# Seven block products for eight in the output products of two layers

### What does this kernel compute?

```python
# first block, D_MODEL = BRANCH = 2048, 512 tokens
y = (o.astype(z.dtype) * jax.nn.silu(z)) @ w_out
x = x + rmsnorm(y, g_post[i])
...
# second block, two layers; mem has 256 rows
for l in range(DEPTH_2):
    h = rmsnorm_2(x, pre_norm_g[l])
    ...
    mem_n = rmsnorm_2(mem, mem_norm_g[l])
    m_out = memory_attention(q_mem.reshape(b, s, MEM_HEADS, MEM_HEAD_DIM), mem_n, w_mk[l], w_mv[l])
    y = jnp.concatenate([a_out, c_out, m_out], axis=-1) * jax.nn.silu(gate)
    o = y @ w_o[l]
    x = x + rmsnorm_2(o, post_norm_g[l])
```

### What was edited?

The change takes the output products ahead of both latent layers, in chunk pairs 2 to 6 (output tiles 4 to 13). Input tiles 0 to 7 are multiplied as before, 48 matmuls of 512 columns a pair (`half_product`). Input tiles 8 to 15 are taken as a two by two block product over odd and even input tiles, the two output tiles of the pair, and the two halves of the tokens, with seven block products (the Winograd form of Strassen's scheme), each of 12 matmuls of 256 columns: 84 matmuls of 256 columns in place of 48 of 512. GpSimd forms the sums of activation blocks (16 operations of 128 by 256, once for each product) and of weight blocks (four of 128 by 512 a pair); their high and low parts are made in units of 512 columns; VectorE copies the partial products out of PSUM (seven copies a pair), GpSimd combines them (five additions a pair), and VectorE adds them to the accumulator. The weights are laid out for this on the host. The loads of the output chunks and the matmul loop are unrolled. The load, norm and split of the memory rows move behind pair 6, to the last two chunks, and the first memory values wait for two pieces of `m_lo`, not for all eight. The evaluation of the rope angles is spread over the pairs.

```diff
+    SU, TW, TILES = 512, 2048, S // 2
+    Q0, Q1 = 2, KT // 2 - 2
+    NP = Q1 - Q0 + 1
+    M_FIRST = (2, 3, 0, 1, 4, 5, 6, 7)
...
-        h_hi, h_lo = sb("h_hi", KT * S, F32R), sb("h_lo", KT * S, F32R)
+        h_all = sb("h_all", 2 * KT * S, F32R)
+        h_hi, h_lo = h_all[:, 0:KT * S], h_all[:, KT * S:2 * KT * S]
...
-                with sp.Fori(2, MEMORY // 2) as i:
-                    for p in range(2):
-                        load2(p, i, 2)
+                for p in range(4, KT):
+                    load2(WO + p)
+                load2(MEMORY, width=MW[0])
+                sp.wait_ge(chunk_done, pair_of(l, Q1)[0].n + 1)
+                for n in range(4):
+                    part = tile(M_FIRST[2 * n] // 2, 2 * S)
+                    sp.dma_start(m_raw[:, part], memT[:, part]).then_inc(m_in[n], 16)
+                load2(MEMORY + 1, width=MW[1])
                 for n, width in enumerate(MW):
-                    load2(MEMORY + n, width=width)
+                    if n >= 2:
+                        load2(MEMORY + n, width=width)
...
+            def turned_sums(l, m):
+                b11, b12, b21, b22 = (g[:, (2 * KT // 2 + 4 * m + x) * TILES:(2 * KT // 2 + 4 * m + x + 1) * TILES] for x in range(4))
+                t1, t2, t3, t4 = (t_part(t_raw, m)[:, x, 1, :] for x in range(4))
+                done = (l * 4 + m) * 4
+                pool.tensor_tensor(t1, b12, b11, ALU.subtract).then_inc(t_sum, 1)
+                pool.tensor_tensor(t3, b22, b12, ALU.subtract).then_inc(t_sum, 1)
+                pool.wait_ge(t_sum, done + 2)
+                pool.tensor_tensor(t2, b22, t1, ALU.subtract).then_inc(t_sum, 1)
+                pool.wait_ge(t_sum, done + 3)
+                pool.tensor_tensor(t4, b21, t2, ALU.subtract).then_inc(t_sum, 1)
...
+            def weight_sums(l, q):
+                c, d, no = pair_of(l, q)
+                w, s2, s1 = raw[c.slot], s_two[:, 0:SU], s_two[:, SU:2 * SU]
+                pool.wait_ge(loaded[c.slot], (c.uses + 1) * 16)
+                if q > Q0:
+                    pool.wait_ge(unit_lo, (no - 1) * 6 + 4)
+                pool.tensor_tensor(s1, w[:, A21], w[:, A22], ALU.add).then_inc(s_sum, 1)
+                pool.wait_ge(s_sum, no * 4 + 1)
+                pool.tensor_tensor(s2, s1, w[:, A11], ALU.subtract).then_inc(s_sum, 1)
+                pool.tensor_tensor(w[:, A21], w[:, A11], w[:, A21], ALU.subtract).then_inc(s_sum, 1)

+            def last_weight_sum(l, q):
+                c, d, no = pair_of(l, q)
+                w = raw[c.slot]
+                pool.wait_ge(s_sum, no * 4 + 3)
+                pool.wait_ge(unit_lo, no * 6 + 3)
+                pool.tensor_tensor(w[:, A11], w[:, A12], s_two[:, 0:SU], ALU.subtract).then_inc(s_sum, 1)
...
-                add_squares(sqacc, sq_no(l, POSTN), KT)
+                pool.wait_ge(chunk_done, chunk2(l, WO + 1).n + 1)
+                for m in range(4):
+                    turned_sums(l, m)
+                add_first_squares(sqacc, sq_no(l, POSTN))
+                weight_sums(l, Q0)
+                for t in (2, 3):
+                    add_square(sqacc, t + sq_no(l, POSTN), t % 2)
...
+            def block_product(c, bank_, unit, src, first, last):
+                for m in range(4):
+                    both = src(m)
+                    w = slice(unit.start + m * P, unit.start + (m + 1) * P)
+                    to, high_, low_ = bank(bank_, TILES), hi[c.slot][:, w], lo[c.slot][:, w]
+                    pe.matmul(to, high_, both[:, 0, :], start=first and m == 0, stop=False, skip_group_check=True)
+                    pe.matmul(to, high_, both[:, 1, :], start=False, stop=False, skip_group_check=True)
+                    ins = pe.matmul(to, low_, both[:, 0, :], start=False, stop=last and m == 3, skip_group_check=True)
+                return ins
...
+            def out_pair(l, q):
+                c, d, no = pair_of(l, q)
+                pe.wait_ge(unit_lo, no * 6 + 3)
+                if q > Q0:
+                    pe.wait_ge(folded, no * 7 - 2)
+                block_product(c, 1, UNIT[0], y_block(0, 0), True, False).then_inc(product_done, 1)
+                pe.wait_ge(unit_lo, no * 6 + 4)
+                pe.wait_ge(t_low, l * 4 + 4)
+                if q > Q0:
+                    pe.wait_ge(folded, no * 7)
+                block_product(c, 2, UNIT[1], t_block(1), True, False).then_inc(product_done, 1)
+                block_product(c, 3, UNIT[2], t_block(0), True, False).then_inc(product_done, 1)
+                pe.wait_ge(half_lo, no + 1)
+                pe.wait_ge(evacuated[c.slot], c.accs)
+                half_product(d, 0, acc[c.slot][:, :]).then_inc(half_done, 1)
+                pe.wait_ge(folded, no * 7 + 2)
+                block_product(c, 2, UNIT[3], t_block(2), False, False).then_inc(product_done, 1)
+                pe.wait_ge(unit_lo, no * 6 + 6)
+                pe.wait_ge(folded, no * 7 + 3)
+                block_product(c, 1, UNIT[2], y_block(1, 0), False, True).then_inc(product_done, 1)
+                block_product(c, 3, UNIT[0], y_block(1, 1), False, True).then_inc(product_done, 1)
+                pe.wait_ge(lo_done, c.n + 1)
+                pe.wait_ge(folded, no * 7 + 4)
+                block_product(c, 2, UNIT[1], t_block(3), False, True).then_inc(chunk_done, 1)
+                pe.wait_ge(lo_done, d.n + 1)
+                pe.wait_ge(evacuated[d.slot], d.accs)
+                half_product(d, 1, acc[d.slot][:, :]).then_inc(chunk_done, 1)
...
             def out_product(l):
-                with pe.Fori(1, KT // 2) as i:
-                    for p in range(2):
-                        features(chunk2(l, WO + p, i, 2), h_hi, h_lo)
+                for t in (2, 3):
+                    features(chunk2(l, WO + t), h_hi, h_lo)
+                for q in range(Q0, Q1 + 1):
+                    out_pair(l, q)
+                for t in (KT - 2, KT - 1):
+                    features(chunk2(l, WO + t), h_hi, h_lo)
...
-                pe.wait_ge(m_done, l * ODD + ODD)
+                pe.wait_ge(m_done, l * ODD + 2)
                 memory_values(1)
                 sums(added, sq_no(l, PREN) + 2)
+                pe.wait_ge(m_done, l * ODD + ODD)
...
+            def first_units(l, q):
+                c, d, no = pair_of(l, q)
+                w = raw[c.slot]
+                act.wait_ge(s_sum, no * 4 + 3)
+                if q > Q0:
+                    act.wait_ge(product_done, (no - 1) * 6 + 4)
+                else:
+                    act.wait_ge(chunk_done, c.n - 1)
+                unit_high(c, UNIT[3], w[:, A21], unit_hi)
+                if q > Q0:
+                    act.wait_ge(product_done, (no - 1) * 6 + 5)
+                unit_high(c, UNIT[2], s_two[:, SU:2 * SU], unit_hi)
+                if q > Q0:
+                    act.wait_ge(product_done, (no - 1) * 6 + 6)
+                unit_high(c, UNIT[0], w[:, A11], unit_hi)
+                act.wait_ge(chunk_done, c.n - 1)
+                unit_high(c, UNIT[1], s_two[:, 0:SU], unit_hi)
...
+            def out_pair(l, q):
+                c, d, no = pair_of(l, q)
+                w = raw[c.slot]
+                act.wait_ge(s_sum, no * 4 + 4)
+                act.wait_ge(product_done, no * 6 + 1)
+                unit_high(c, UNIT[0], w[:, A11], unit_hi)
+                if q > Q0:
+                    for t in (2 * q - 2, 2 * q - 1):
+                        made_square(l, t)
+                act.wait_ge(product_done, no * 6 + 3)
+                unit_high(c, UNIT[2], w[:, A12], unit_hi)
+                unit_high(c, UNIT[1], w[:, A22], hi_done)
+                act.wait_ge(chunk_done, d.n - 1)
+                act.activation(hi[d.slot][:, HALF[1]], raw[d.slot][:, HALF[1]], ACT.Copy).then_inc(hi_done, 1)
...
+            def out_pair(l, q):
+                c, d, no = pair_of(l, q)
+                w = raw[c.slot]
+                more = q < Q1
+                dve.wait_ge(product_done, no * 6 + 1)
+                if no > 0:
+                    dve.wait_ge(fixes, no * 5)
+                fold(p1[:, :], 1)
+                dve.wait_ge(product_done, no * 6 + 2)
+                fold(p16[:, :], 2)
+                unit_low(c, UNIT[0], w[:, A11], no * 6 + 5, unit_lo)
+                dve.wait_ge(product_done, no * 6 + 3)
+                fold(p15[:, :], 3)
+                unit_low(c, UNIT[2], w[:, A12], no * 6 + 6, unit_lo)
+                unit_low(c, UNIT[1], w[:, A22], None, lo_done)
+                half_low(d, 1, no)
+                if l == 0:
+                    angles(q)
+                dve.wait_ge(product_done, no * 6 + 4)
+                fold(fix[1][:, TILES:S], 2)
+                dve.wait_ge(product_done, no * 6 + 5)
+                fold(fix[0][:, 0:TILES], 1)
+                if more:
+                    first_unit_lows(l, q + 1, 0)
+                dve.wait_ge(product_done, no * 6 + 6)
+                fold(fix[0][:, TILES:S], 3)
+                if more:
```

(223 more changed lines are left out.)

25 lines of the change are left out of this document (19 added, 6 removed).

### What does the profiler show before the change?

One profiled execution on the slowest core, in us unless ns is written; L12 is line 12 of the kernel. 1 busy time (PEld: TensorE's weight loads), 2 busy tenths in 40 slices (PEclk: granted clock), 3 DMA queues, 4 the chain that ended last, 5 costly groups with the idle time before them and its releaser, 6 DMA issues.

```text
span 2207.3 us, 27611 instructions
## 1 busy us (share of the span) xinstructions
PE 2190.0 (99%) x10348; PEld 1823.7 (83%) x10348; DVE 1375.6 (62%) x2016; ACT 815.8 (37%) x1249; POOL 111.9 (5%) x151
## 2 busy tenths in 40 slices
PE   8999999999999999999999999999999999999998
PEld 7888888888888888888888888888888888888887
DVE  6687788874248643567677732386434677677665
ACT  6433434442235421334333532345213443335221
POOL 0100001101110100000000011101000000000000
PEclk9999999999999999999999999999999999999999
DMA  7455545452247222225444432373222253435432
GB/s 280 168 157 154 163 151 159 143 186 101 97 147 268 93 96 96 76 74 158 136 140 120 167 120 95 128 272 113 98 95 74 65 158 125 144 116 159 174 118 109
DMA packets 90141, 303.05 MB, mean 137 GB/s; under 512 B 7440, under 2 KB 48656, under 8 KB 66768
## 3 DMA queue, kind: packets, MB, share of 16 engines
q1 hardware_dynamic: 83760, 270.81, 37.5%
q10 hardware_dynamic: 4896, 17.30, 2.1%
q0 software_dynamic: 1408, 13.89, 1.7%
HBM read 253.74 MB, written 48.23 MB: 137 GB/s over the span
## 4 chain that ended last, share of the span: by engine, by line
PE 95%; DVE 2%; DMA 1%; issue 1%; ACT 0%; SPq 0%; POOL 0%; DVEq 0%; POOLq 0%; ACTq 0%
PE acc L551 72%; PE sc L551 11%; PE ov L551 5%; PE ov L715 1%; PE sc L896 1%; PE sc L897 1%; PE sc L702 1%; PE sc L701 1%; DMA raw<-w_dram 1%; DMA g<-xT_dram 0%; PE acc L736 0%; PE acc L737 0%; PE acc L570 0%; PE acc L566 0%; PE acc L740 0%
## 5 line engine op out<-in xcount | busy, mean ns | idle before, releaser
L551 PE MATMUL acc<-h_hi,hi 128*128 128x512 f32 x2240 | 876.5, 391 | 8.0 <-DVE h_lo L1479 8.0
L551 PE MATMUL acc<-h_lo,hi 128*128 128x512 f32 x2240 | 873.0, 390 | 0.0
L551 PE MATMUL acc<-h_hi,lo 128*128 128x512 f32 x2240 | 872.6, 390 | 0.0
L1387 DVE TENSOR_TENSOR lo<-raw,hi 128x2048 fp32r<-128x2048 f32 (+3 forms) x178 | 390.6, 2194 | 353.1 <-ACT hi L1006 351.3
L551 PEld LDWEIGHTS acc<-h_hi,hi 128*128 128x128 f32 x2240 | 421.1, 188 | 97.7 <-issue 11.4
L551 PEld LDWEIGHTS acc<-h_hi,lo 128*128 128x128 f32 x2240 | 421.1, 188 | 88.3
L551 PEld LDWEIGHTS acc<-h_lo,hi 128*128 128x128 f32 x2240 | 421.3, 188 | 84.9
L1006 ACT ACTIVATE hi<-raw 128x2048 fp32r<-128x2048 f32 (+3 forms) x178 | 327.5, 1840 | 398.6 <-PE acc L551 256.6
L1088 ACT ACTIVATE prob<-prob,st 128x256 f32<-128x256 f32 x128 | 63.6, 498 | 109.4 <-DVE st L1540 109.4
L1020 ACT ACTIVATE sq<-acc 128x512 f32<-128x512 f32 x32 | 19.2, 600 | 224.0 <-PE acc L551 217.1
L1330 ACT ACTIVATE prob<-sc,st 128x512 f32<-128x512 f32 x64 | 44.2, 690 | 43.6 <-DVE st L1959 43.6
(11 more groups left out here) (306 smaller groups left out, 2882.6 us busy)
## 6 DMA issues: line engine op xcount, KB each, us to landing
raw<-w_dram SPq DMA_DIRECT2D x170, 1024.0 KB, 4.9
turned<-pt SPq DMA_DIRECT2D x32, 512.0 KB, 3.2
pt<-turned SPq DMA_DIRECT2D x64, 256.0 KB, 4.9
turned<-pt SPq DMA_DIRECT2D x32, 448.0 KB, 3.0
pt<-turned SPq DMA_DIRECT2D x64, 224.0 KB, 4.1
xr<-residual ACTq DMA_DIRECT2D x16, 512.0 KB, 5.1
residual<-g ACTq DMA_DIRECT2D x16, 512.0 KB, 4.7
raw<-w_dram SPq DMA_DIRECT2D x8, 896.0 KB, 6.7
```

Source lines behind the costliest of these rows:

```text
L551: ins = pe.matmul(to, a, b, start=first and n == 0, stop=last and n == 2)
L1387: dve.tensor_tensor(lo[c.slot][:, 0:width], raw[c.slot][:, 0:width], hi[c.slot][:, 0:width].bitcast(F32), ALU.subtract).then_inc(lo_done, 1)
```

### How long did it take before?

| | |
|---|---|
| median of 3 runs | 2207.29 us (2206.96 to 2207.38) |
| the profiled execution: its own time, as the span of its page | 2207.3 us |
| granted TensorE clock, mean | 0.999 |
| PE busy | 2190.0 us (99%) |
| PE weight load (PEld) busy | 1823.7 us (83%) |
| VectorE (DVE) busy | 1375.6 us (62%) |
| ScalarE (ACT) busy | 815.8 us (37%) |
| GpSimd (POOL) busy | 111.9 us (5%) |
| chain of waits | PE 95%, DVE 2%, DMA 1%, issue 1% |

### What was expected?

TensorE was taken to bound the kernel where the change acts. From 2207.3 us, 8 us saved and 2 us for tight places and waits gave 2201.3 us; predicted 2201.5 us, range 2198.5 to 2208.

### Faster or slower?

Change in run time: +0.31%.

The changed kernel takes 2213.97 us (median of 7 runs, 2213.12 to 2215.83) against 2207.38 us before (2206.96 to 2209.52): a ratio of 1.0031, 95% interval 1.0021 to 1.0041. It is slower by 0.3%, 6.6 us, where 5.9 us less than before was forecast, and it lies outside the range.

The account below looks back on a forecast made before the run.

Parts of the forecast that it names:

- the new form saves 0.8 us a pair, 8 us in all: Output products on TensorE: a pair falls from 21.8 to 21.0 us, 8 us over the ten pairs of both layers.
- a third of the 13.6 us: Output products: narrow matmuls at half the wide ones' cost would save 13.6 us; a third is lost to the narrower form.
- helpers keep up within the pairs: Within a pair's 21 us: GpSimd about 11 us, VectorE some 10; the chain to the next pair leaves 2 to 3 us.
- the memory's split at the end is tight: Last two chunks: memory norm and split (16 x 0.51 us, eight splits) crowd in; shares a 2 us allowance.
- the first pair costs a part of 2 us: Each layer's first pair: GpSimd's 16 activation sums (about 11 us), three weight sums (4 us) within two chunks; shares 2 us.
- the way to be slower: All ten pairs: GpSimd, slowed beside VectorE, stalls each 2 us, giving back 20 us: 2219 us; slower by over 0.2%: 0.12.

### Why was the prediction wrong?

**The main cause.** The changed kernel is 6.6 us slower because the first seven-product pair of each layer starts late: TensorE stands for 4.1 us and 3.8 us behind GpSimd's serial sums, and then runs 3.4 us at half clock, which costs 1.45 us and 1.48 us. With a wait of 0.7 us in a later pair that is 11.5 us lost in the two output products, against 6.7 us that the new form saved there. With half of the activation sums moved to VectorE these two waits fell to 1.0 us and nothing, the clock stayed up, and the kernel took 2204.24 us, faster than before (ratio 0.9981). With matmuls put into the wait, so that only the clock was spared, it took 2210.96 us, 3.0 us less than the changed kernel.

**That the new form saves 0.8 us a pair, 8 us in all: right in kind, 1.3 us too high.** It was computed from the spacing of wide matmuls (0.227 us) and narrow ones (0.120 us), not from half. A pair measures 21.0 us, as forecast. Once waits and clock are taken out, the two output products are 6.7 us shorter than before, 0.7 us a pair; with half of the activation sums moved to VectorE they leave 6.8 us. Where the missing 1.3 us are isn't traced; rounding of the two spacings is part of it. The forecast put what the narrower form costs at a third of the 13.6 us that it would save at half price; by its own numbers it is 5.6 us, two fifths. The Trainium skill, "TensorE: Matmul & The Clock Gate", section "LDWEIGHTS (loading the stationary operand)", puts the load of 128 columns of weights at the columns over 1.2, which makes an estimated 107 ns; the traces space narrow matmuls at 120 ns, near that, and no run here tells whether the load sets it.

**That helpers keep up within the pairs: right but for 0.7 us, with more work than forecast.** GpSimd was put at 11 us of a pair's 21 and VectorE at 10; from one first half product to the next GpSimd is busy for 10.9 to 14.8 us and VectorE for 12.2 to 16.0. There was room for it: TensorE waits once there, 0.68 us.

**That the memory's split at the end is tight: it cost nothing that can be told.** With plain products in every pair, and the memory's late place and the unrolled loops kept, the kernel took 2208.77 us, ratio 1.0003 to the kernel before (0.9993 to 1.0012), and its output products took as long as before, 165.37 and 161.84 us.

**That the first pair costs a part of 2 us: this step failed.** It was put as "about 11 us" of activation sums and "4 us" of weight sums within two chunks, 21.8 us, so 15 us with room to spare. The chain was 25.7 us long (489.17 to 514.87 us):

| step of the chain, first layer | forecast | measured |
|---|---|---|
| 16 activation sums | 11 us | 16.6 us |
| first squares, in GpSimd's queue between them | left out | 1.3 us |
| three weight sums | 4 us | 5.1 us |
| high and low parts of the first three units | left out | 2.7 us |

Two things were missed. The queue was not walked from end to end: the squares stand in it by the program's order, and a sum is of no use before two more engines have split it. And the durations were taken from additions that ran beside an idle or differently occupied VectorE. Beside VectorE's subtractions with two SBUF inputs a sum of 0.74 us takes 1.60 or 2.66 us: in the first layer that adds 4.5 us to the activation sums (1.92 and three times 0.86) and 1.0 us to the first weight sum. With VectorE's subtractions on the sums cut to a sixteenth, three of the four long sums fell back to 0.74 us, the weight sum to 1.29, and the kernel took 2204.56 us. Either miss was about as large as the wait: the parts left out are 4.0 us and the slowing is 5.5 us, where TensorE stood for 4.1. The forecast did name GpSimd slowed beside VectorE as the way to be slower, but placed it in every pair and at 2219 us; in the pairs there was room, and it struck once a layer. The Trainium skill, "SBUF — State Buffer", section "SBUF: two separate sides", says that VectorE and GpSimd share a port pair under an exclusive lock, taken for a whole instruction, also by a VectorE operation with two SBUF inputs against a GpSimd operation that reads SBUF. The trace agrees: the long sums end at 494.16 and 497.24 us, 0.59 us after the VectorE operation beside them (493.57 and 496.65), and aren't slowed in proportion.

**That a wait costs what it lasts: missed altogether.** TensorE's clock was not in the sum, since before the change its mean was 0.999. After standing for 4.1 us TensorE was granted 0.51 for about 3.4 us, and a narrow matmul took 0.21 us for 0.12. So each of the two waits cost over a third more than its length.

### What carries over to other kernels?

A form that saves a few per cent of each matmul stretch needs its operands before the first stretch: walk the whole chain up to it, every operation in each queue's order, over the last engine that splits or copies, and compare it with the time that TensorE covers. Take GpSimd's durations from a stretch in which VectorE does what it will do then, or keep the two from running two-input operations at the same time. When TensorE would stand for some 4 us, add the half clock behind it; a wait of 1 us did not bring it.

### What did the runs show of the hardware?

The contention of VectorE and GpSimd goes both ways: beside GpSimd's weight sums VectorE's conversion and scaling of 128 by 512 (L1928, L1929) took 1.51 and 1.40 us, while before the change they took 0.42 and 0.49 us with GpSimd idle. ScalarE's four copies of the activation sums took 1.06 us each, all of them beside GpSimd's operations.

The granted clock did not fall while TensorE stood but about 1 us after it had begun again (at 515.98 us, with matmuls from 514.93), and it came back after 3.4 us of matmuls without a gap. In the second layer it was the same, 1.2 us after the start and 3.5 us long.
